# Splitting one "operands ready" signal in the last two recurrence halves: grams on a signal of their own ahead of the state operands, and the state operands turned between the first and second gram pair

### What is the reference?

```python
def wkv7_scan(r, w, k, v, kk, a):
    ...
    def step(state, xs_t):
        r_t, w_t, k_t, v_t, kk_t, a_t = xs_t
        sa = jnp.einsum('bhvk,bhk->bhv', state, -kk_t)
        state = (state * w_t[:, :, None, :] + sa[..., None] * (kk_t * a_t)[:, :, None, :]
                 + v_t[..., None] * k_t[:, :, None, :])
        return state, jnp.einsum('bhvk,bhk->bhv', state, r_t)
    ...
```

### Which lines change?

VectorE does its `out_add` after BKO instead of ahead of KRO, and gives a new signal, `grams_ready`, with the last product of BKO. TensorE waits for `grams_ready` instead of `decayed` ahead of the first pair; it transposes BKS, and waits for its copy, between the first and the second pair. The transposes go to the banks 2 and 3 of PQ, which the second pair writes next, instead of to PP. The wait for the `out_add` moves to the first pair's writes to PP. The number of matmuls, transposes and copies is as before.

```diff
@@ rw_act @@
             for n in range(2):
                 act.wait_ge(ev["bk_turned"], 2 * hf + n + 1)
-                o.tell(nc.scalar.copy(BKT[:, n, :], PP[:, n, 1, :]), ev["bk_tok"])
+                o.tell(nc.scalar.copy(BKT[:, n, :], PQ[:, 2 + n, :]), ev["bk_tok"])
 
             for m in range(16):
                 act.wait_ge(ev["gram_diag"], 16 * hf + m + 1)
@@ rw_dve @@
             spent(mul(KRD[:, :, 0, :], KKN, EX[0]))
             dve.wait_ge(ev["bonus_mm"], hf + 1)
             o.tell(v.tensor_tensor(flat(BON), PQ[:, 2:4, :].rearrange("p a b -> p (a b)"), flat(V), ALU.mult), o.order)
-            out_add((1, 7)[hf], (0, 3)[hf])
             expo(4)
             for j in range(J):
                 ins = mul(KRO[:, j, 1], h(EX[1], 0)[:, 2 * j:2 * j + 2, :], hi(R)[:, 2 * j:2 * j + 2, :])
@@
             spent(ins)
             expo(6)
             mul(osl(BKO[:, 0]), lo(AA), h(EX[0], 0))
-            mul(osl(BKO[:, 1]), lo(K), h(EX[0], 0))
+            o.tell(mul(osl(BKO[:, 1]), lo(K), h(EX[0], 0)), ev["grams_ready"])
+            out_add((1, 7)[hf], (0, 3)[hf])
             expo(7)
             mul(BKS[:, 0], t0(AA), w(EX[0], 1))
             mul(BKS[:, 1], t0(K), w(EX[0], 1))
@@ rw_pe @@
             out_pieces(pe, mm, (1, 7)[hf], 0, 8)
-            pe.wait_ge(ev["o2_added"], (1, 4)[hf])
-            pe.wait_ge(ev["decayed"], hf + 1)
-            for w in range(2):
-                for j in range(J):
-                    ins = nc.tensor.transpose(PP[:, w, 1, j * P:(j + 1) * P], BKS[:, w, j, :], ID)
-                ins.then_inc(ev["bk_turned"], 1)
+            both = [slice(0, 64), slice(64, P)]
             pe.wait_ge(ev["rv_tok"], 2 * hf + 2)
-            pe.wait_ge(ev["bk_tok"], 2 * hf + 2)
-            both = [slice(0, 64), slice(64, P)]
+            pe.wait_ge(ev["grams_ready"], hf + 1)
             for pair in range(8):
                 t, j, m0 = pair // 4, pair % 4, 2 * pair
+                if pair == 1:
+                    pe.wait_ge(ev["decayed"], hf + 1)
+                    for w in range(2):
+                        for i in range(J):
+                            ins = nc.tensor.transpose(PQ[:, 2 + w, i * P:(i + 1) * P], BKS[:, w, i, :], ID)
+                        ins.then_inc(ev["bk_turned"], 1)
+                    pe.wait_ge(ev["bk_tok"], 2 * hf + 2)
                 if pair >= 2:
                     pe.wait_ge(ev["gram_diag"], 16 * hf + m0 - 2)
                 for w in range(2):
                     for e, rows in enumerate(both):
                         mm(PQ[:, (m0 + e) % 4, w * T:(w + 1) * T], BKD[rows, w, j, t * P:(t + 1) * P],
                            KRD[rows, j, :, t * P:(t + 1) * P], start=True, stop=True)
+                if pair == 0:
+                    pe.wait_ge(ev["o2_added"], (1, 4)[hf])
                 if pair >= 2:
                     pe.wait_ge(ev["gram_out"], 16 * hf + m0 - 2)
                 for w in range(2):
```

### What did one profiled run look like?

The page is one execution under the profiler, slowest core; times in us unless marked ns, Lnnn a source line. Parts: engine busy times, 40 slices in busy tenths (PEclk is TensorE's granted clock), DMA queues, the critical chain, the costliest instruction groups (busy, mean ns, idle before and its releaser), DMA issues. The chain is left out here.

```text
span 3767.3 us, 52100 instructions
## 1 busy us (share of the span) xinstructions
PE 3570.1 (95%) x21362; PEld 3127.8 (83%) x21362; DVE 2332.2 (62%) x2655; ACT 1473.2 (39%) x1287; POOL 82.8 (2%) x110
## 2 busy tenths in 40 slices
PE   8997799999999999999999999987989989999998
PEld 8986589999988888888888798976656878888887
DVE  3544545987767776666666665366674456666666
ACT  3233333345543333333333433443342433333333
POOL 2000000000000000000000000000100000000000
PEclk9999799999999999999999999998999999999999
DMA  4452244546667675555555454431013435555554
GB/s 182 168 191 88 97 160 174 203 172 235 230 246 245 237 257 207 200 201 200 206 201 200 156 179 169 146 112 45 35 68 134 146 136 190 189 189 189 189 189 145
DMA packets 122896, 650.48 MB, mean 173 GB/s; under 512 B 10736, under 2 KB 43888, under 8 KB 49552
## 3 DMA queue, kind: packets, MB, share of 16 engines
q1 hardware_dynamic: 116512, 622.30, 46.5%
q0 software_dynamic: 6256, 26.34, 1.9%
HBM read 620.81 MB, written 27.79 MB: 172 GB/s over the span
## 5 line engine op out<-in xcount | busy, mean ns | idle before, releaser
L2286 DVE TENSOR_TENSOR w_low<-ring,w_high 128x2048 fp32r<-128x2048 f32 (+1 forms) x540 | 1233.0, 2284 | 933.0 <-ACT w_high L1218 932.5
L1218 ACT CAST w_high<-ring 128x2048 fp32r<-128x2048 f32 (+1 forms) x540 | 1026.1, 1901 | 1717.8 <-PE pairs L2534 1255.6
L2532 PE MATMUL pairs<-x_t,w_high 128*128 128x256 f32 x2592 | 745.5, 288 | 19.5 <-DVE w_low L2286 11.2
L2534 PE MATMUL pairs<-x_t,w_low 128*128 128x256 f32 x2592 | 738.1, 285 | 0.0
L2533 PE MATMUL pairs<-x_t,w_high 128*128 128x256 f32 x2592 | 738.1, 285 | 0.0
L2577 PE MATMUL quad<-x_t,w_high 128*128 128x512 f32 x1984 | 703.7, 399 | 9.9 <-DVE w_low L2286 9.9
L2532 PE MATMUL pairs<-w_high,act_high 128*128 128x512 f32 x1568 | 611.5, 390 | 5.4 <-ACT arena L767 3.5
L2533 PE MATMUL pairs<-w_low,act_high 128*128 128x512 f32 x1568 | 610.9, 390 | 0.0
L2534 PE MATMUL pairs<-w_high,act_low 128*128 128x512 f32 x1568 | 610.6, 389 | 0.0
L2578 PE MATMUL quad<-x_t,w_low 128*128 128x256 f32 x1984 | 557.6, 281 | 0.0
L2532 PEld LDWEIGHTS pairs<-x_t,w_high 128*128 128x128 f32 x2592 | 502.8, 194 | 22.5 <-DVE w_low L2286 11.8
(11 more groups left out here) (527 smaller groups left out, 2989.9 us busy)
## 6 DMA issues: line engine op xcount, KB each, us to landing
ring<-pu SPq DMA_DIRECT2D x128, 1024.0 KB, 4.8
ring<-pv SPq DMA_DIRECT2D x128, 1024.0 KB, 4.8
ring<-f SPq DMA_DIRECT2D x128, 1024.0 KB, 4.7
ring<-win SPq DMA_DIRECT2D x48, 1024.0 KB, 4.8
ring<-dn SPq DMA_DIRECT2D x32, 1024.0 KB, 4.7
ring<-rw SPq DMA_DIRECT2D x24, 1024.0 KB, 4.8
ring<-wout SPq DMA_DIRECT2D x16, 1024.0 KB, 4.7
ring<-wq SPq DMA_DIRECT2D x16, 1024.0 KB, 4.8
```

The lines of the kernel that those rows point to most:

```text
L1218: nc.scalar.copy(WH[s % 2][:, 0:w], flat(ring[s])[:, 0:w]).then_inc(ev["split_high"], 1)
L2286: v.tensor_tensor(WL[s % 2][:, 0:w], flat(ring[s])[:, 0:w], WH[s % 2][:, 0:w].bitcast(F32), ALU.subtract).then_inc(ev["split_low"], 1)
L2532: mm(out, stat[0], mov[0], start=start, stop=False, skip_group_check=True)
L2534: return mm(out, stat[1], mov[0], start=False, stop=stop, skip_group_check=True)
```

### How fast was the old version?

| what | value |
|---|---|
| median of 3 executions | 3768.26 us (3763.14 to 3768.76) |
| the profiled execution's own time, and its span | 3769.01 us, 3767.3 us |
| busy share of the span: TensorE, VectorE, ScalarE | 95%, 62%, 39% |
| first half: TensorE without work, from and to | 2626.4 to 2633.9 us, mean granted clock 0.71 |
| first half: transposes, then first pair of grams | 2633.9 to 2639.8 us, granted clock 0.50 |
| first half: the other seven pairs | 2639.8 to 2654.5 us, granted clock 1.00 |
| second half: TensorE without work, from and to | 2759.7 to 2767.2 us, mean granted clock 0.70 |
| second half: transposes, then first two pairs | 2767.2 to 2776.0 us, granted clock 0.50 |
| second half: the other six pairs | 2776.0 to 2788.0 us, granted clock 0.99 |

### What was expected?

The bound was VectorE's product chain, then the transposes, their copy and eight gram pairs. Order 2.9 us plus clock 2.1 us gave 5.0 us: 3768.3 - 5.0 = 3763.3 us, range 3758.5 to 3768.0.

### Faster or slower?

Run time stayed within half a per cent, down by 0.17%.

The changed kernel takes 3761.19 us (median of 20 executions, 3756.08 to 3765.74), against 3767.28 us for the kernel before in as many: a ratio of 0.9983, 95% interval 0.9977 to 0.999, or 6.1 us less (by the interval 3.8 to 8.7 us less). The profiled execution of the changed kernel has a span of 3759.4 us.

What follows compares the result with a forecast made beforehand.

Steps and rivals of the forecast that it cites:

- the chain: Where the change acts: waits run through VectorE's product chain, the transposes, their copy and eight gram pairs; TensorE idles 7.66 us.
- The order: Gram pairs, each half: every pair moves one place ahead, one 1.65 us period falls away, less 0.2; 2.9 us in all.
- the subtracted 0.2 us a half: First pair, at clock 0.50, ends near 2767.4 in the second half, 0.2 us after the transposes could have begun.
- The clock: Gram pairs: TensorE begins 3 us earlier, one pair becomes fast in the second half, half a one in the first; 2.1 us.
- The way to slower: First pair and transposes, with waits between, leave the clock at 0.50 through all pairs: 3782 us; chance of slower 0.04.

### Why was the prediction right, and where its terms were off?

**The main cause.** The kernel became 6.1 us faster (3767.28 to 3761.19 us) because the first of eight pairs of gram matmuls moved into time in which TensorE had stood idle, ahead of the transposes that wait for VectorE's last product. That did two things in each half: one pair's period left the chain, and TensorE's clock was up for more of the work that stayed on it. The two gram stages (in each half the stretch from VectorE's bonus product, line L2163, which ends the work common to both kernels, to the first instruction behind the last masking of grams) shrank from 55.47 to 48.27 us in the profiles, 7.2 us. With the transposes put back ahead of the first pair and all else as changed, the kernel took 3767.76 us and the stages 55.32: nothing of the gain was left.

**What was forecast: 3763.3 us, 5.0 us less, most likely within 0.2%.** The measured 3761.19 us is in the range of 3758.5 to 3768.0, and 6.1 us is inside 0.2% (7.5 us). The forecast started from 3768.3, the median of 3 executions, which lay 1.0 us above that of 20, so the forecast difference was short by 1.1 us. The direction, the chain and the split into order and clock held; both terms were too small (together 5.0 against 7.2 us in the gram stages), and the second came in part by another way than forecast. That the total came so near is partly luck: the median moved by less than the stages did.

**The order, forecast 2.9 us.** The step was: every pair takes the place of the one ahead of it, and one period of 1.65 us falls away at the end, less 0.2 us because the first pair at the low clock would end after the transposes could begin. Measured with filler matmuls (products that nobody reads) that keep the clock at 1.00 in both orders, the stages took 24.94 and 24.59 us with the order of before and 23.10 and 22.76 with the new one: 1.84 and 1.83 us a half, 3.7 us. The subtraction was wrong. The copies that gate the first pair came 1.2 us earlier, not about 1, the pair started 4.57 us behind the bonus product, and the transposes started 7.69 us behind it, where they had started 7.78 before. They were not late at all, and the subtracted 0.2 us a half was not paid: in the first half, where the pair ran at the low clock, it ended at 2633.11, within 0.1 us of VectorE's last product. The order was worth one period and a little more.

**What the out_add's place gave.** VectorE's `out_add` was moved behind BKO, so that the operands of the first pair come before it. It was forecast as about 1 us of earlier start for the pair. With it put back, the pair started 5.77 us behind the bonus product instead of 4.57, and the transposes were 1.14 us late; the stages took 49.50 us instead of 48.27. Thus it is what keeps the pair inside the idle time at the low clock: a pair then takes 3.1 us (2.08 for its first four products and 1.05 more), and there was just room for it.

**The clock, forecast 2.1 us: one pair fast in the second half and half a one in the first.** The rest of the 7.2 us, 3.5 us, is this: 1.4 us in the first half and 2.1 in the second. In the first half the pair behind the transposes took 1.65 us to the start of the next (2635.76 to 2637.41), where the one in its place took 3.05 before (2636.69 to 2639.74): 1.4 us, one whole pair and not half a one. The kernel before, and then the changed one:

```profile
2636.69 2.08 PE L2980 MATMUL quad<-arena 64*128 64x256 f32 x8 [0.77 <-ACT arena L1181]
...
2639.74 1.15 PE L2980 MATMUL quad<-arena 64*128 64x256 f32 x8
```

```profile
2635.76 1.14 PE L2981 MATMUL quad<-arena 64*128 64x256 f32 x8 [0.68 <-ACT arena L1181]
...
2637.41 1.13 PE L2981 MATMUL quad<-arena 64*128 64x256 f32 x8
```

In the second half the forecast missed the way: the clock did not only come back earlier, it had not fallen yet. TensorE's idle time ahead of the first pair was only 3.31 us (4.45 in the first half), and the first pair and the transposes ran fast (1.13 and 1.09 us, the transposes 0.85 us less than before); the clock then fell for the second pair (2.00 us for its first four products) and came back in the third, so that one pair behind the transposes ran slow where two had. The idle time was shorter there since the output projection ahead of it ended later, after a stretch in which the clock stood at a mean of 0.67 and 0.75, and at 1.00 in the kernel before in the same work. The changed kernel, and then the kernel before:

```profile
2740.30:2743.00 2.70, 2.70 (x5) 1.19 (x6) 2.62 (x5) 0.00 (x0) 0.00 (x0) 0.67 0.00 0
2743.00:2746.30 3.30, 3.30 (x7) 1.31 (x7) 3.23 (x7) 0.04 (x1) 0.00 (x0) 0.75 0.00 0
```

```profile
2744.26:2746.96 2.70, 2.70 (x7) 1.26 (x8) 2.62 (x5) 0.00 (x0) 0.00 (x0) 1.00 0.00 0
2746.96:2750.26 3.30, 3.00 (x8) 1.10 (x7) 3.23 (x7) 0.03 (x1) 0.00 (x0) 1.00 0.00 0
```

No edit touches these instructions, and with the out_add put back the same stretch ran at 1.00, so this looks like a circumstance of the execution and not of the edit; only one execution of the changed kernel was profiled, so that is not shown. The way in which the second half gained is thus partly luck, and the clock's share may differ from one execution to the next. Within the kernel before it differed already: with the same instructions one pair ran slow in the first half (stage 27.15 us) and two in the second (28.32 us). That the clock is what these pairs hang on was shown by itself: 16 filler matmuls in the idle time of the old order, whose result nobody reads, held the clock at 1.00 and shortened the stages by 2.21 and 3.73 us, 5.9 in all; that kernel took 3759.9 us. The Trainium skill, page "TensorE: Matmul & The Clock Gate", section "What's actually happening", says that the clock gate watches TensorE's activity on a schedule that does not start with the kernel, and that the point of change varies for that reason. The two unequal halves of the kernel before agree with it; no run here shows that schedule itself.

**The way to slower did not come.** It was that the clock would stay low through all pairs, for 3782 us. In the profiles of the changed kernel, of its three variants and of the old order with fillers it was never low for more than two whole pairs that stood behind the transposes.

**From the stage to the whole.** The stage gained 7.2 us in the profiled executions and the median 6.1. The medians do not resolve single microseconds: the time ahead of the first gram stage, where all the kernels measured are the same, was 2620.95 us in one profile and 2626.61 in another. With the new order and the clock kept up by fillers, the stages were 9.6 us shorter, and the median 7.3; with the old order and fillers they were 5.9 us shorter, and the median 8.2. That the 3.7 us of order reach the end in full at an equal clock is thus argued from the stage, not shown in the total.

### What carries over to other kernels?

When an engine waits for the last of several operands, split the signal by first use: work that needs only the early operands fits into the wait, if nothing else that gates it (here copies on ScalarE behind the exponentials) comes later than that. Count what leaves the chain by the period of the pipeline, then look at the granted clock of the work behind the gap: behind gaps of 4.45, 5.65 and 7.66 us TensorE's work began at a clock of 0.50, so that such a gap is paid a second time by what follows, and work moved into it, or even matmuls without use, may give back as much as the order does (5.9 us in the stages here, against 3.7). For an effect of some 0.1% compare the stage in the traces as well as the total, and don't take the one for the other.

### What did the runs show of the hardware that was not expected?

Filler matmuls delayed nothing here and gave about as much as the change: 32 matmuls of 256 columns in two idle stretches of 7.66 us made the kernel 8.2 us faster (3768.07 to 3759.9, ratio 0.9978), of which the gram stages show 5.9.

The clock can be low while TensorE is busy. In the changed kernel it stood at a mean of 0.67 in a stretch of 2.70 us that TensorE was busy from end to end (2740.30 to 2743.00), with no gap of over 0.58 us in the 10 us before; ahead of it stood 1.96 us of small matmuls (operands of 8 rows). In the kernel before the same work ran at 1.00. So the clock does not fall only after a gap, and what made it fall here stays open.

The same instructions get another clock from one execution to the next. In the 20 executions of the changed kernel the mean granted clock was 0.976 in the fastest (3756.08 us) and 0.972 in the slowest (3765.74 us). Between the two gram stages, in code that is the same in all, three kernels took 106.1 us in their profiles (the kernel before, the changed one, and the new order with fillers) and three 104.5 us (the old order with fillers, the transposes put back, the out_add put back). The clock explains it; first the kernel before, then the one with fillers and the old order, in the same work:

```profile
2673.35:2678.35 5.00, 5.00 (x30) 5.00 (x31) 1.81 (x3) 0.83 (x2) 0.42 (x1) 0.66 0.00 0
```

```profile
2669.62:2674.62 5.00, 5.00 (x45) 5.00 (x46) 2.12 (x4) 0.97 (x2) 1.28 (x1) 1.00 0.01 3
```

TensorE was busy for all of the 5 us in both, and finished 30 matmul records in the one and 45 in the other.
